# A hybrid decoder layer on one core: the schedule of eight sample states inside the linear-attention stage

## The diff under test

The eight states are updated and read earlier. `S_STEP` goes from 6, 10, 12, 13, 17, 19, 20, 24 to 3, 6, 8, 10, 13, 15, 17, 20, and the table `R_STEP` (7, 11, 14, 14, 18, 21, 21, 25) goes: each state is now read at the step after its update (4, 7, 9, 11, 14, 16, 18, 21). The groups in PSUM change with it, and head 0 has one too, so VectorE has one more instruction for `oA`. The value buffers are three instead of five, all in the area of the heads' outputs, and the aq0 copy waits for nothing. Pool's queue has more loads ahead of its first store, and its prompt stores later among the others.

```diff
-                if x["kind"] == "aq0" and m == 0:
-                    act.wait_ge(s("gs_new"), 1 + x["m0"] // 2)
...
-        V0, V1, V2, V3, V4 = (at(c, GH * GDV) for c in (4160, 5200, 15536, 16576, 17616))
-        vwide = [V0, V1, V2, V3, V4, V3, V4, V4]
-        V_FREE = [0, 0, 0, 0, 0, 4, 5, 7]
-        O_FREE = [0, 3, 6, 8]
-        S_STEP, R_STEP = [6, 10, 12, 13, 17, 19, 20, 24], [7, 11, 14, 14, 18, 21, 21, 25]
-        S_FIRST, S_LAST = (0, 2, 5), (None, 1, 4, 7)
+        VA, VB, VC = (at(c, GH * GDV) for c in (17616, 16576, 15536))
+        vwide = [VA, VB, VC, VA, VB, VA, VB, VA]
+        V_FREE = [0, 0, 0, 1, 2, 4, 5, 6]
+        O_FREE = [0, 3, 7, 8]
+        S_STEP = [3, 6, 8, 10, 13, 15, 17, 20]
+        S_FIRST, S_LAST = (0, 1, 4, 7), (0, 3, 6, 7)
...
             def read_out(step):
-                for b in range(NS):
-                    if R_STEP[b] != step:
-                        continue
+                if step - 1 in S_STEP:
+                    b = S_STEP.index(step - 1)
                     pe.wait_ge(s("gs_new"), b + 1)
...
                 pe.wait_ge(s("kd_tok"), h + 1)
-                pe.wait_ge(s("aT"), 2 * h + 1)
+                pe.wait_ge(s("aT"), 2 * h + 2)
...
-                if h >= 1:
-                    dve.wait_ge(s("gs_read"), S_LAST[h] + 1)
-                if h == 1:
+                dve.wait_ge(s("gs_read"), S_LAST[h] + 1)
+                if h == 0:
                     dve.tensor_copy(oA, ps[:, 7, 0:GDV]).then_inc(s("aT"), 1)
-                elif h >= 2:
+                else:
                     dve.tensor_tensor(oA, oA, ps[:, 7, 0:GDV], ALU.add).then_inc(s("aT"), 1)
...
                 load_values(1)
-                store_prompt(0)
                 load_state(2)
                 load_values(2)
+                load_state(3)
                 store_state(0)
-                load_state(3)
                 load_values(3)
-                load_values(4)
+                store_prompt(0)
                 store_state(1)
                 load_state(4)
-                store_prompt(1)
+                load_values(4)
                 store_state(2)
                 load_state(5)
                 store_state(3)
                 load_values(5)
                 load_state(6)
+                store_prompt(1)
                 store_state(4)
                 load_values(6)
                 load_state(7)
+                store_state(5)
+                load_values(7)
+                store_state(6)
                 store_prompt(2)
-                store_state(5)
-                store_state(6)
-                load_values(7)
                 store_state(7)
```

More of the change, by code:

```diff
@@ L424, in copy_tiles @@
                     to = dst[:, m0 + m, :]
-                if x["kind"] == "aq0" and m == 0:
-                    act.wait_ge(s("gs_new"), 1 + x["m0"] // 2)
[L427 to L430, removed]
+                if x.get("phase") == "gla" and x["kind"] in ("ak0", "av0") and m == 0:
+                    half = 2 * (x["kind"] == "av0") + x["m0"] % 4 // 2
+                    act.wait_ge(s(f"stored{half}"), 32)
+                    act.wait_ge(s("gs_read"), half + 5)
                 act.activation(halves(to), banks(n), ACT.Copy).then_inc(tile_read["act"], 1)
```

## The program it belongs to

```python
def step(S, inp):                       # per chunk of the prompt; a sample is one chunk of one token
    qc, kc, vc, gc = inp
    b = jnp.cumsum(gc, axis=1)
    ...
    o = jnp.einsum('bhij,bjhv->bihv', a, vc) + jnp.einsum('bihd,bhdv->bihv', qc * jnp.exp(b), S)
    kd = kc * jnp.exp(blast[:, None] - b)
    S = S * jnp.exp(blast)[..., None] + jnp.einsum('bjhd,bjhv->bhdv', kd, vc)
    return S, o
```

## The kernel as it stood

| | |
|---|---|
| three runs | 1288.33, 1294.25, 1295.73 us, median 1294.25 |
| the profiled execution | 1294.25 us, its span 1292.6 us |
| TensorE busy | 1211.6 us, 94% of the span |
| VectorE, ScalarE busy | 606.3 us (47%), 466.4 us (36%) |
| mean granted TensorE clock | 0.967 |
| moved by DMA | 225.53 MB, mean 174 GB/s |

### Profiler output for the unedited kernel

One profiled execution on the slowest core, in us unless ns is written; L12 is line 12 of the kernel. 1 busy time (PEld: TensorE's weight loads), 2 busy tenths in 40 slices (PEclk: granted clock), 3 DMA queues, 4 the chain that ended last, 5 costly groups with the idle time before them and its releaser, 6 DMA issues. The chain is left out here.

```text
span 1292.6 us, 23305 instructions
## 1 busy us (share of the span) xinstructions
PE 1211.6 (94%) x9759; PEld 1143.1 (88%) x9759; DVE 606.3 (47%) x971; ACT 466.4 (36%) x756; POOL 100.2 (8%) x180
## 2 busy tenths in 40 slices
PE   5889999999988899999989889998999999999997
PEld 4779998989977899899878689997999999999997
DVE  3522133646331434355457364656665566543332
ACT  3264233455332453244244153423333323322222
POOL 0000001100010001110121011000000000000000
PEclk9889999999998999999989789997999999999999
DMA  9555457553254313341347278632688878256761
GB/s 295 172 189 163 131 168 271 186 185 104 86 177 166 109 50 127 111 137 62 120 135 232 85 258 293 226 104 59 217 279 286 264 256 277 78 164 222 246 221 68
DMA packets 164225, 225.53 MB, mean 174 GB/s; under 512 B 7172, under 2 KB 147838, under 8 KB 162716
## 3 DMA queue, kind: packets, MB, share of 16 engines
q1 hardware_dynamic: 148864, 125.85, 31.7%
q10 hardware_dynamic: 1684, 54.56, 11.6%
q0 software_dynamic: 13600, 44.01, 9.9%
HBM read 200.81 MB, written 78.10 MB: 216 GB/s over the span
## 5 line engine op out<-in xcount | busy, mean ns | idle before, releaser
L376 PE MATMUL ps<-actH,whi 128*128 128x260 f32 x2064 | 439.8, 295 | 11.7 <-DVE actL L625 4.0
L376 PE MATMUL ps<-actH,wlo 128*128 128x260 f32 x2064 | 420.3, 286 | 0.0
L376 PE MATMUL ps<-actL,whi 128*128 128x260 f32 x2064 | 420.2, 286 | 0.0
L376 PEld LDWEIGHTS ps<-actH,whi 128*128 128x128 f32 x2064 | 323.6, 192 | 32.6 <-issue 27.2
L376 PEld LDWEIGHTS ps<-actL,whi 128*128 128x128 f32 x2064 | 323.5, 192 | 0.0
L376 PEld LDWEIGHTS ps<-actH,wlo 128*128 128x128 f32 x2064 | 323.3, 192 | 0.0
L360 DVE TENSOR_TENSOR wlo<-wraw,whi 128x2048 fp32r<-128x2048 f32 (+2 forms) x95 | 141.2, 1498 | 191.8 <-ACT whi L347 191.3
L347 ACT ACTIVATE whi<-wraw 128x2048 fp32r<-128x2048 f32 (+2 forms) x95 | 119.4, 1275 | 123.9 <-PE ps L376 94.4
L431 ACT ACTIVATE arena<-ps 128x520 f32<-128x520 f32 x74 | 44.4, 600 | 211.4 <-PE ps L376 206.3
L376 PE MATMUL ps<-gH,whi 128*128 128x260 f32 x352 | 71.6, 285 | 0.0
L376 PE MATMUL ps<-gH,wlo 128*128 128x260 f32 x352 | 71.4, 284 | 0.0
(11 more groups left out here) (336 smaller groups left out, 1423.0 us busy)
## 6 DMA issues: line engine op xcount, KB each, us to landing
wraw<-in_w_in SPq DMA_DIRECT2D x38, 1024.0 KB, 5.5
out_win_s<-in_cache_win ACTq DMA_DIRECT2D x16, 2046.0 KB
wraw<-in_w_up SPq DMA_DIRECT2D x44, 512.0 KB, 6.0
out_win_s<-in_cache_win ACTq DMA_DIRECT2D x8, 2044.0 KB
arena<-in_w_ada SPq DMA_DIRECT2D x12, 1024.0 KB, 11.9
wraw<-in_w_ada SPq DMA_DIRECT2D x12, 1024.0 KB, 5.2
raw_gates<-arena SPq DMA_DIRECT2D x24, 260.0 KB, 5.3
arena<-raw_gates POOLq DMA_DIRECT2D x24, 260.0 KB, 4.2
```

The source lines that it names most:

```text
L376: last = pe.matmul(ps[:, 2 * (n % 2) + a, 0:HT], wt, X[:, k0 + j, a * HT:a * HT + HT], start=begin and j == 0 and wt is hi and X is H, sto ...
```

## On the chip

The edit cost 1.6% of the run time.

The changed kernel took 1313.88 us (median of 4 runs, 1311.42 to 1314.56), the kernel before, run beside it, 1292.21 us: 1.0165 times as long, 95% interval 1.013 to 1.0201 and 21.7 us between the medians. In a second session it took 1309.08 against 1290.08, 1.0153 (1.0135 to 1.0171), 19.0 us. The forecast was 1316 us, a ratio of 1.0168. The execution that the profile shows took 1316.87 us and is not among the four.

The account below looks back on a forecast made before the run. TensorE, busy 94% of the span, was taken to bound the kernel. New waits 5.2 + 5.2 + 7.2, less 2.5, plus 6.6 for its clock, make 21.7 us on 1294.25: 1316 us, range 1307 to 1323.

Parts of the forecast that it names:

- The first wait: Sample 0, update step 3, read-out step 4: TensorE waits 5.2 us for VectorE's update; bounds 0.9 and 9.2 us.
- The second: Update step 8, read-out step 9, at head 1's opening: new TensorE wait of 5.2 us; bounds 3.5 and 5.3.
- the third: Update step 15, read-out step 16, at head 2's opening: new TensorE wait of 7.2 us; bounds 7.2 and 8.9.
- Step 18: Update step 17, read-out step 18: the old 2.51 us wait goes, 0 taken as remaining, 2.5 us gained.
- The clock: TensorE's granted clock falls behind each of three new waits, 2.2 us each, 6.6 us together; bounds 0 and 8.4.
- The burst of transfers: Seven loads ahead of pool's first store, 1.5 MB more at the stage's start: 0 us taken, bounds 0 and 4.
- The sum: Over the whole kernel: waits 15.1 us net plus 6.6 us for the clock, 21.7 us slower.
- the one without a fall of the clock: At the new waits: they come but the clock falls once or not at all, 1309 to 1312 us; chance 10%.
- The rival of the late transfers: At the stage's start: first values take 11.1 us, a copy or weight load comes late, 1320 to 1324 us; 13%.
- the faster one: At the read-outs: every update is done before TensorE comes and the 2.51 us wait goes, 1291.7 us; chance 3%.
- the rival that placed two read-outs otherwise: At 8/9 and 15/16: TensorE arrives later than placed, so only the new wait at 3/4 comes, 1299 us; 4%.

Follow-up runs that it names:

- the filled kernel: Changed kernel with 9, 9 and 13 useless matmuls on TensorE ahead of its three long read-out waits; 1305.00 us, ratio 1.0131 to the kernel before.
- the transfers alone: Kernel before with its own step tables, but the changed kernel's three value buffers and order of pool's transfers; 1290.87 us against 1292.23, ratio 0.9995.
- only the first read-out was moved: Changed kernel with only the read-out of sample 0 moved from step 4 to step 7; 1307.44 us, ratio 1.0104 to the kernel before.
- all read-outs moved: Changed kernel with the read-outs of samples 0, 2 and 5 moved to steps 7, 10 and 18; 1293.66 us against 1293.49 for the kernel before.
- VectorE's other order: Changed kernel with VectorE's updates of samples 2 and 5 ahead of the opening of heads 1 and 2; 1302.19 us, ratio 1.0083 to the kernel before.

## Looking back

### Why the prediction was right, step by step

- **The first wait**, 5.2 forecast, 5.29 measured (5.32 to 5.53 in four other executions with the same place). The transfer's time was the term in doubt, 0.9 to 9.2 us; it landed after 7.3 us. Every link of the chain held its length from the old trace.
- **The second**, 5.2 forecast, 5.07 measured, and **the third**, 7.2 forecast, 7.08 measured. That both hang on VectorE's opening was argued from the order of the queues; moving the updates alone took one away and cut the other to 1.31 us.
- **Step 18**, 0 forecast for what remains, 0.64 measured. I had worked out 0.5 us at the full clock and taken 0 because the clock would be low there. It was back: it rose about 3.5 us behind the third wait, before the tile ended that the chain starts from. The gain is 1.9 and not 2.5 us.
- **The clock**, 6.6 us forecast (2.2 for each fall), 6.1 by the rows and 5.6 by the filled kernel. The step is mis-sized for the third wait, 1.44 us by the filled kernel where I took 2.2, since much of the low stretch lay inside this wait (the last section).
- **The burst of transfers**, 0 forecast, with a bound of 4: 0.9995 (0.9976 to 1.0015) with the transfers alone, and the first values landed after 7.3 us, not 11.1.
- The sum was 21.7 us; the stage grew by 22.5 (22.1 in the second session), the medians by 21.7 and 19.0. The small errors (0.6 too little at step 18, 0.5 to 1 too much for the clock) cancel in part, and that one session's medians give the forecast to the tenth is luck: their interval is 4.6 us to either side.
- Of the rivals, the one without a fall of the clock (15.1 to 17.3 us) is not far from the second session's 19.0; what rules it out is the clock, which fell behind all three waits in both sessions. The rival of the late transfers and the faster one miss by the landing time and by the waits, and the rival that placed two read-outs otherwise misses by two waits in the trace.

### What to carry to other kernels

When work is moved earlier, work out producer and consumer apart: an earlier update was free, an earlier read-out, placed in the queue of the engine that bounds the kernel, cost all that the change cost. A wait in that queue is priced by the instruction that the producer must pass first in its own queue (here a whole opening of a head), read from the old trace, and by what the clock loses behind it. The filled kernel shows that the second price is paid for standing still and not for being late. And a step grid that fits one sample doesn't fit the next: of the eight pairs of steps the five that had been in the table before gave one wait, of 0.64 us, and the three new ones waited 5.3, 5.1 and 7.1 us.

### What the runs showed of the hardware that I had not expected

- TensorE with 31 useless matmuls ahead of its waits had the shorter time (1305.0 against 1309.1 us in the medians, 5.6 us in the stage's rows), since its granted clock stayed at 2.4 GHz.
- What the clock costs behind a wait is not set by the wait's length. In the changed kernel 5.3 us ran at the lower clock behind the 5.29 us wait and only 3.5 us behind the 7.08 us wait (means 0.62 and 0.75 over 7 us). In shorter windows the clock was low from about 199.8 to 206.6 and from 292.0 to 298.8 us, so that more of the second stretch lay inside the wait: over the 7 us from 292.5, 2.8 us of them still waiting, the mean was 0.55. But where only the first read-out was moved, the same 7.08 us wait was followed by 5.9 us at the lower clock, a mean of 0.58.

```profile
292.50:299.50 7.00, 4.17 (x25) 3.36 (x26) 2.74 (x6) 0.65 (x2) 1.30 (x2) 0.55 0.36 109
```

```profile
286.38:293.38 7.00, 7.00 (x40) 6.19 (x41) 0.00 (x0) 0.66 (x2) 1.29 (x2) 0.58 0.43 150
```

- Whether the clock falls behind a wait of 2 to 3 us differs from one execution to the next. Behind the wait of 2.9 us that ends at 431.15 in the kernel before, it stayed at 1.00 in seven of the thirteen profiled executions, that one and both of the changed kernel among them, and fell in the other six; with all read-outs moved, where it ends at 427.90, the mean was 0.58. Behind the 1.96 us wait at step 18 it fell once, in the kernel with VectorE's other order, and stayed at 1.00 in the two others. So the 1.00 behind 431.15 in the earlier trace rows was one outcome of two. Behind each wait of 5 us or more that a read-out had, it fell, thirteen times out of thirteen.

```profile
427.90:434.90 7.00, 7.00 (x41) 6.61 (x42) 2.83 (x6) 2.00 (x9) 1.69 (x4) 0.58 0.28 81
```

- An fp32 matmul of 256 columns on 128 rows, each with its own load of weights, took 0.44 us at the full clock (7.07 us for 16), where I had taken 0.25 us from matmuls on 64 rows that alternate between the two halves of the array (2.00 us for 8, the chunk updates).
